# Heavy units and pairs spread to units 48 and 66, masks by four additions, own sums by one product, attention with negated scores

## What was changed

`LIGHT_AFTER` puts the last heavy unit at index 47 in place of 45 (counted from 0), with 30 light units ahead of it in place of 28. `PAIR_AT` takes the scores of the pairs at units 27 to 66 in place of 28 to 64. The masks are added four pairs at a time, with the sign turned. Queries are scaled by a negative factor, so the scores come negated, a minimum gives the negated top directly, and two small VectorE operations of each pair fall away; the pairs of `b` also lose the exponential of their missing sink. Heads are copied for two pairs at a time. The sums of squares of the core's own tokens are no longer products of their own over a doubled copy of `x`, but are spread from the sums of all tokens by one small product.

```diff
 HEAVY = ("kb0", "vb0", "kb1", "vb1")
-LIGHT_AFTER = (1, 1, 1, 3) + (2,) * 12
+LIGHT_AFTER = (2, 1, 1, 2, 2, 3, 2, 2, 1, 2, 2, 3, 2, 3, 2, 3)
...
-PAIR_AT = tuple(range(28, 46, 3)) + tuple(range(46, 66, 2))
+PAIR_AT = (27, 33, 35, 38, 41, 44, 47, 48, 52, 54, 56, 58, 60, 62, 65, 66)
...
-                nc.gpsimd.tensor_copy(x_twice[:, ks, :, :], x[:, ks, None, 0:C].to_broadcast([P, X_KT, 2, C])).then_inc(
-                    x_doubled, 1)
                 nc.gpsimd.tensor_copy(x_own[:, ks, :], x[:, ks, 0:C]).then_inc(x_kept, 1)
...
-            for i in range(NPAIR):
-                nc.gpsimd.tensor_tensor(pair_bias(i), pair_bias(i), consts[:, MASK:MASK + pair_keys(i)],
-                                        ALU.add).then_inc(biases_masked, 1)
+            for i in range(0, NPAIR, GROUP):
+
+                keys = pair_keys(i)
+                both = four_biases(i)
+                mask = consts[:, None, MASK:MASK + keys].to_broadcast([P, GROUP, keys])
+                nc.gpsimd.tensor_tensor(both, mask, both, ALU.subtract).then_inc(biases_masked, 1)
...
             def exp_scores(i):
                 keys = pair_keys(i)
                 act.wait_ge(top_ready, i + 1)
-                A(prob[:, i % 2, 0:keys], prob[:, i % 2, 0:keys], ACT.Exp, bias=minus_top[:, i:i + 1],
-                  accum_out=row_sum[:, i:i + 1])
-                A(sink_exp[:, i:i + 1], sink_gap[:, i:i + 1], ACT.Exp).then_inc(exp_ready, 1)
+                ins = A(prob[:, i % 2, 0:keys], prob[:, i % 2, 0:keys], ACT.Exp, bias=minus_top[:, i:i + 1], scale=-1.0,
+                        accum_out=row_sum[:, i:i + 1])
+                if i < PAIRS:
+                    ins = A(sink_exp[:, i:i + 1], consts[:, SINK + i:SINK + i + 1], ACT.Exp, bias=minus_top[:, i:i + 1])
+                ins.then_inc(exp_ready, 1)
...
-                A(heads[0:C, i, C:P], bank[VALUES][0:C, 0:C], ACT.Copy)
-                A(heads[C:P, i, C:P], bank[VALUES][C:P, C:P], ACT.Copy).then_inc(heads_hi, 1)
+                A(heads[0:C, i - 1:i + 1, C:P], two_pairs()[0:C, :, 0:C], ACT.Copy)
+                A(heads[C:P, i - 1:i + 1, C:P], two_pairs()[C:P, :, C:P], ACT.Copy).then_inc(heads_hi, 1)
...
-            def mean_x():
+            def pick_x():
                 dve.wait_ge(x_summed, X_PARTS)
-                pick(x_ss[:, 0:1], ROW_T, C, two[:, 0:C])
                 pick(x_ss[:, 1:2], SCORES, P, ident)
                 pick(x_ss[:, 2:3], PROBS, P, ident)
-                V.tensor_scalar(x_ms[:], x_ss[:], 1.0 / D, EPS, ALU.mult, ALU.add).then_inc(x_ms_ready, 1)
+                V.tensor_scalar(x_ms[:, 1:3], x_ss[:, 1:3], 1.0 / D, EPS, ALU.mult, ALU.add).then_inc(x_picked, 1)
+
+            def mean_own():
+
+                dve.wait_ge(own_spread, 1)
+                V.tensor_scalar(x_ms[:, 0:1], bank[ROW_T][:, 0:1], 1.0 / D, EPS, ALU.mult, ALU.add).then_inc(x_ms_ready, 1)
 
             def head_view(tile):
...
+                dve.wait_ge(biases_masked, i // GROUP + 1)
                 if i >= 2:
                     dve.wait_ge(prob_turned, i - 1)
-                start = consts[:, SINK + i:SINK + i + 1] if i < PAIRS else NEG
+                start = minus_sink[:, i:i + 1] if i < PAIRS else -NEG
                 V.tensor_tensor_reduce(out=prob[:, i % 2, 0:keys], in0=bank[SCORES][:, 0:keys], in1=pair_bias(i),
-                                       scale=1.0, scalar=start, op0=ALU.add, op1=ALU.max,
-                                       accum_out=top_logit[:, i:i + 1]).then_inc(scores_read, 1)
-                dve.wait_ge(scores_read, i + 1)
-                if i < PAIRS:
-                    V.tensor_tensor(sink_gap[:, i:i + 1], start, top_logit[:, i:i + 1], ALU.subtract)
-                else:
-                    V.memset(sink_gap[:, i:i + 1], NEG)
-                V.tensor_scalar(minus_top[:, i:i + 1], top_logit[:, i:i + 1], -1.0, None, ALU.mult).then_inc(top_ready, 1)
+                                       scale=1.0, scalar=start, op0=ALU.add, op1=ALU.min,
+                                       accum_out=minus_top[:, i:i + 1]).then_inc(top_ready, 1)
 
             def softmax_scale(i):
...
-                in_order(V.tensor_tensor(denom[:, i:i + 1], row_sum[:, i:i + 1], sink_exp[:, i:i + 1], ALU.add))
-                in_order(V.reciprocal(inv[:, i:i + 1], denom[:, i:i + 1]))
+                total = row_sum[:, i:i + 1]
+                if i < PAIRS:
+                    total = denom[:, i:i + 1]
+                    in_order(V.tensor_tensor(total, row_sum[:, i:i + 1], sink_exp[:, i:i + 1], ALU.add))
+                in_order(V.reciprocal(inv[:, i:i + 1], total))
                 V.tensor_scalar(prob[:, i % 2, 0:keys], prob[:, i % 2, 0:keys], inv[:, i:i + 1], None,
...
-                dve.wait_ge(heads_hi, i + 1)
-                V.tensor_tensor(heads[0:C, i, 0:C], bank[VALUES][0:C, 0:C], heads[0:C, i, C:P].bitcast(F32), ALU.subtract)
-                V.tensor_tensor(heads[C:P, i, 0:C], bank[VALUES][C:P, C:P], heads[C:P, i, C:P].bitcast(F32),
+                pairs = slice(i - 1, i + 1)
+                dve.wait_ge(heads_hi, i // 2 + 1)
+                V.tensor_tensor(heads[0:C, pairs, 0:C], two_pairs()[0:C, :, 0:C], heads[0:C, pairs, C:P].bitcast(F32),
+                                ALU.subtract)
+                V.tensor_tensor(heads[C:P, pairs, 0:C], two_pairs()[C:P, :, C:P], heads[C:P, pairs, C:P].bitcast(F32),
                                 ALU.subtract).then_inc(heads_ready, 1)
...
                     products(SCORES, x[:, k, 0:P], x[:, k, 0:P], k)
-                    products(PROBS, x[:, k, P:S], x[:, k, P:S], k)
-                pe.wait_ge(x_doubled, i + 1)
-                for k in range(i * X_KT, (i + 1) * X_KT):
-                    ins = products(ROW_T, x_twice[:, k, :, :].rearrange("p c d -> p (c d)"), x[:, k, 0:C], k)
+                    ins = products(PROBS, x[:, k, P:S], x[:, k, P:S], k)
                 ins.then_inc(x_summed, 1)
+
+            def spread_own():
+
+                pe.wait_ge(x_picked, 1)
+                M(bank[ROW_T][:, 0:1], two[0:C, :], x_ss[0:C, 1:2], start=True, stop=True).then_inc(own_spread, 1)
 
             def sum_h(n):
...
                 if i:
-                    pe.wait_ge(scores_read, i)
+                    pe.wait_ge(top_ready, i)
...
-                dst = bank[VALUES][:, 0:P]
+                dst = two_pairs()[:, i % 2, :]
...
-        mask = np.where(np.arange(S) // C <= c, 0.0, NEG).astype(np.float32)
+        mask = np.where(np.arange(S) // C <= c, 0.0, -NEG).astype(np.float32)
```

More of the change, by code:

```diff
@@ L186, in build @@
         x = at("x", [P, KT, S], o_1)
-        x_twice = at("x_twice", [P, KT, 2, C], o_1 + KT * S * 4)
         kT_b = at("kT_b", [P, PAIRS, S], o_1)
@@ L231, in build @@
         row_rs = sb("row_rs", [P, ROWS, 8])
-        top_logit = sb("top_logit", [P, NPAIR])
+        minus_sink = sb("minus_sink", [P, PAIRS])
         minus_top = sb("minus_top", [P, NPAIR])
-        sink_gap = sb("sink_gap", [P, NPAIR])
-        sink_exp = sb("sink_exp", [P, NPAIR])
+        sink_exp = sb("sink_exp", [P, PAIRS])
         row_sum = sb("row_sum", [P, NPAIR])
-        denom = sb("denom", [P, NPAIR])
+        denom = sb("denom", [P, PAIRS])
         inv = sb("inv", [P, NPAIR])
@@ L255, in build @@
         x_hi, x_lo, x_own_lo = sem("x_hi"), sem("x_lo"), sem("x_own_lo")
-        x_doubled, h_doubled = sem("x_doubled"), sem("h_doubled")
+        h_doubled = sem("h_doubled")
+        x_picked, own_spread = sem("x_picked"), sem("own_spread")
         x_kept, x_summed, x_ms_ready, x_rs_ready = sem("x_kept"), sem("x_summed"), sem("x_ms_ready"), sem("x_rs_ready")
@@ L262, in build @@
         rows_turned, rows_taken = sem("rows_turned"), sem("rows_taken")
-        scores_ready, scores_read, top_ready, exp_ready = (sem("scores_ready"), sem("scores_read"), sem("top_ready"),
-                                                           sem("exp_ready"))
+        scores_ready, top_ready, exp_ready = sem("scores_ready"), sem("top_ready"), sem("exp_ready")
         dve_step, prob_ready, prob_turned, probT_ready = (sem("dve_step"), sem("prob_ready"), sem("prob_turned"),
@@ L303, in unit_landed, with two_pairs @@
             return landed[u % SLOTS], 16 * sum(v not in TRIPLES for v in range(u % SLOTS, u + 1, SLOTS))
+        def two_pairs():
+            return bank[VALUES][:, 0:2 * P].rearrange("p (j q) -> p j q", j=2)
         def turned(b):
@@ L314, in pair_bias, with four_biases @@
             return bias[:, i * P:(i + 1) * P] if i < PAIRS else bias[:, BIAS_B + n * S:BIAS_B + (n + 1) * S]
+        def four_biases(i):
+            keys = pair_keys(i)
+            start = i * P if i < PAIRS else BIAS_B + (i - PAIRS) * S
+            return bias[:, start:start + GROUP * keys].rearrange("p (n s) -> p n s", n=GROUP)
         def row_banks(b):
@@ L399, in _ @@
             nc.gpsimd.memset(minus_half[:], -0.5).then_inc(power_ready, 1)
+            nc.gpsimd.memset(qT[:], 0.0).then_inc(queries_cleared, 1)
```

(37 more changed lines are left out.)

## The program it belongs to

```python
xn = rms_norm(h, norm_mix_g[l])
proj = xn @ w_in[l]
q_a, k_a, v_a, q_b, k_b, v_b, g_a, g_b = jnp.split(proj, offsets, axis=-1)
o_a = mixer_a(q_a, k_a, v_a, q_norm_a[l], k_norm_a[l], sink_a[l], t5_bias)
o_b = mixer_b(q_b, k_b, v_b, q_norm_b[l], k_norm_b[l], rel_bias_b[l])
merged = jax.nn.sigmoid(g_a) * (o_a @ w_branch_a[l]) + jax.nn.sigmoid(g_b) * (o_b @ w_branch_b[l])
h = h + merged @ w_out[l]
hn = rms_norm(h, norm_ffn_g[l])
h = h + (jax.nn.silu(hn @ w_ffn_gate[l]) * (hn @ w_ffn_up[l])) @ w_ffn_down[l]
...
logits = jnp.where(valid, logits + bias, NEG)
probs = jax.nn.softmax(jnp.concatenate([logits, sink_logit], axis=-1), axis=-1)[..., :-1]   # mixer_a
probs = jax.nn.softmax(logits, axis=-1)                                                     # mixer_b
```

## Baseline

| what | value |
|---|---|
| median of 3 runs | 678.39 us |
| profiled execution, its own time | 682.1 us |
| its span on the slowest core (core 2) | 680.1 us |
| spans of the eight cores | 673.3 to 680.1 us |
| busy TensorE products, VectorE, ScalarE, GpSimd | 581.9, 531.0, 477.4, 57.0 us |
| moved by DMA | 222.76 MB, mean 328 GB/s |

### One profiled run, no edit

The page is one execution under the profiler, slowest core; times in us unless marked ns, Lnnn a source line. Parts: engine busy times, 40 slices in busy tenths (PEclk is TensorE's granted clock), DMA queues, the critical chain, the costliest instruction groups (busy, mean ns, idle before and its releaser), DMA issues.

```text
span 680.1 us, 6781 instructions; the slowest of 8 cores (673.3 to 680.1 us)
## 1 busy us (share of the span) xinstructions
PE 581.9 (86%) x2578; PEld 445.1 (65%) x2578; DVE 531.0 (78%) x456; ACT 477.4 (70%) x455; POOL 57.0 (8%) x50
## 2 busy tenths in 40 slices
PE   4998998999999998789788887878888778778796
PEld 4986876787876766567566565656565556555474
DVE  3967777788899999888777787777687777777796
ACT  4656667678799999666777666766667766667675
POOL 2403096120000000000001000000000000000000
PEclk9999999999999999989889898897979998978999
DMA  8999999999999999999999999999999999999993
GB/s 257 323 335 341 331 345 332 338 330 330 310 313 315 339 336 342 337 335 334 333 337 329 344 333 340 340 335 341 338 340 333 344 332 340 341 347 329 334 337 132
DMA packets 20336, 222.76 MB, mean 328 GB/s; under 512 B 2256, under 2 KB 2512, under 8 KB 3920
## 3 DMA queue, kind: packets, MB, share of 16 engines
q1 hardware_dynamic: 20304, 222.33, 97.4%
HBM read 222.06 MB, written 0.26 MB: 327 GB/s over the span
## 4 chain that ended last, share of the span: by engine, by line
DMA 39%; PE 29%; DVE 16%; ACT 8%; POOL 4%; issue 4%; ACTq 0%; SPq 0%; POOLq 0%
DMA raw<-w_triples 33%; DVE w_lo L635 14%; PE bank L868 8%; ACT w_hi L454 6%; PE bank L864 6%; DMA raw<-w 5%; PE bank L884 3%; PE bank L885 3%; PE bank L890 3%; POOL bias L428 3%; PE bank L800 2%; PE bank L959 2%; DMA x<-xT 1%; DVE prob L686 1%; POOL row_rs L409 0%
## 5 line engine op out<-in xcount | busy, mean ns | idle before, releaser
L635 DVE TENSOR_TENSOR w_lo<-raw,w_hi 128x2048 fp32r<-128x2048 f32 (+1 forms) x211 | 472.0, 2266 | 115.8 <-ACT w_hi L454 114.4
L454 ACT ACTIVATE w_hi<-raw 128x2048 fp32r<-128x2048 f32 (+1 forms) x211 | 392.3, 1885 | 150.7 <-DMA raw<-w_triples 107.4
L868 PE MATMUL bank<-w_lo,h_in 128*128 128x512 f32 x352 | 109.1, 435 | 24.6 <-DVE w_lo L635 23.6
L864 PE MATMUL bank<-w_hi,h_in 128*128 128x512 f32 x352 | 106.4, 427 | 14.7 <-ACT w_hi L454 12.6
L868 PEld LDWEIGHTS bank<-w_lo,h_in 128*128 128x128 f32 x352 | 68.6, 205 | 56.8 <-DVE w_lo L635 43.4
L864 PEld LDWEIGHTS bank<-w_hi,h_in 128*128 128x128 f32 x352 | 68.2, 204 | 35.1 <-ACT w_hi L454 12.0
L959 PEld LDWEIGHTS bank<-consts,sums 128*128 128x128 f32 x352 | 49.0, 205 | 27.4 <-ACT sums L535 16.4
L959 PE MATMUL bank<-consts,sums 128*128 128x64 f32 x352 | 49.1, 286 | 18.4 <-ACT sums L535 12.5
L868 PE MATMUL bank<-w_lo,xs 128*128 128x512 f32 x192 | 53.8, 402 | 4.4 <-DVE w_lo L635 3.7
L864 PE MATMUL bank<-w_hi,xs 128*128 128x512 f32 x192 | 55.8, 412 | 0.0
L884 PE MATMUL bank<-w_hi,xs 128*128 128x512 f32 (+1 forms) x144 | 54.4, 382 | 0.0
(11 more groups left out here) (111 smaller groups left out, 449.4 us busy)
## 6 DMA issues: line engine op xcount, KB each, us to landing
raw<-w_triples SPq DMA_DIRECT2D x39, 3072.0 KB, 17.1
raw<-w SPq DMA_DIRECT2D x88, 1024.0 KB, 14.9
raw<-w SPq DMA_DIRECT2D x6, 512.0 KB, 16.2
x<-xT SPq DMA_DIRECT2D x4, 512.0 KB, 9.3
bias<-biases SPq DMA_DIRECT2D x1, 1536.0 KB, 19.1
consts<-small SPq DMA_DIRECT2D x1, 278.0 KB, 2.9
out<-outT SPq DMA_DIRECT2D x2, 128.0 KB, 9.2
```

The costliest lines, as they stand in the source:

```text
L454: A(w_hi[:, u % HI_SLOTS, cs], raw_unit(raw, u)[:, cs], ACT.Copy).then_inc(hi_ready, 1)
L635: V.tensor_tensor(raw_unit(w_lo, u)[:, cs], raw_unit(raw, u)[:, cs], w_hi[:, u % HI_SLOTS, cs].bitcast(F32), ALU.subtract).then_inc(lo_rea ...
L864: M(bank[b.acc][:], operand(b, tile0 + q), hi[:, q * COLS:(q + 1) * COLS], start=tile0 + q == 0, stop=False)
L868: ins = M(bank[b.acc][:], operand(b, tile0 + q), lo[:, q * COLS:(q + 1) * COLS], start=False, stop=u == b.last and q == UNIT_KT - 1)
```

## Timing with the edit

Run time went up by 2.0%.

The changed kernel took 688.83 us (median of four executions, 687.64 to 694.03), the kernel before 678.6 us (median of four, 676.62 to 697.56), 1.5% less; the ratio of the executions that the comparison counts is 1.0201, 95% interval 1.017 to 1.0231. It leaves out executions in which only a part of the cores was slowed, and the 697.56 us of the kernel before, but it keeps those in which all eight were, and the two executions of the changed kernel that it counts are of that kind. That 697.56 us is the one execution of the kernel before that came on record only with the changed kernel's result, beside the three known ahead of it, and it is longer than all four of the changed kernel.

A forecast was written before the change was run, and what follows sets the result against it. The stream of weights was taken to bound the kernel. Backlog falls by about 4 us, so two thirds of the 3.5 us shortfall, 2.4 us, goes: 678.4 - 2.4 = 676.0 us, range 673.6 to 678.6 us.

The forecast's parts named there:

- The stream bounds the kernel, and its shortfall of 3.5 us is the most that can be won: From 160 to 220 us the weight stream runs below 335 GB/s; regaining that, 3.5 us, is the most the change wins.
- A light unit costs TensorE 1.85 us, so two more of them ahead of the last heavy unit cut the backlog: Before the last heavy unit, each light unit gives back about 1.25 us against the supply; two cut TensorE's backlog about 2.5 us.
- The shorter start, by the own sums taken from the sums of all tokens, is worth nothing, since the slots are still filling: At the start, dropping the own sums saves time while the slots are still filling; counted as nothing.
- Four additions for the masks win 1 to 2 us: Between 90 and 120 us TensorE idles 2.5 us; four larger mask additions with less fixed cost win 1 to 2 us.
- The removed VectorE steps of each pair help in 200 to 220 us: In 200 to 220 us, where VectorE is busy 19.5 of 20 us, removing its steps helps; no separate size given.
- The pairs at units 65 and 66 move the shortfall to 220 to 250 us: Strongest way to a loss: late pairs move the shortfall to 220 to 250 us, half larger, about 680.5 us; slower 0.07.

## Afterwards

### Why the prediction was wrong

The forecast was 676.0 us, 0.35% faster; 688.83 us was measured, 1.5% slower by the medians and 2.0% by the executions that the comparison counts. The main cause is not in the work that the change moves or saves, but in TensorE's clock. In all four executions TensorE's granted clock was cut on at least two cores, to means of 0.87 to 0.93 over the kernel. In the traced one it fell to 0.81 on all eight cores from 11 to 17 us on and stayed there to about 177 us on six and 300 us on two, and the transfers, which set the end, fell to a mean of 268 GB/s between 120 and 160 us where the kernel before had 334. The lost and regained transfer time adds to 10.5 us of the 11.1 us by which the two traces' mean spans differ. In an execution where only cores 0 and 1 were cut, they took 685 us and the six others 667 to 671 us.

Where both kernels ran on one chip the forecast's direction came out, and about its size: the changed kernel was 0.5% faster on each of three chips, two with the clock at full in the first 220 us and one with it lowered for both kernels. On the chip where this was traced with the clock at full only about half of the gain arose where it was forecast, so the nearness of the sizes is in part luck.

*The stream bounds the kernel, and its shortfall of 3.5 us is the most that can be won.* That the stream bounds held; that the shortfall is all there is to win held only in part. The stretch meant is 160 to 220 us. With the clock at full its shortfall went from 2.8 to 1.1 us (mean of eight cores, at 337 GB/s, on one chip), and the ratio to the kernel before was 0.9952, 0.9954 and 0.9953 on three chips, which is 3.2 us. The first of these figures accounts for half of the second; the rest lies in other stretches, which the forecast took to be full (of the two traces on that chip, 2.7 us apart in mean span, 0.6 us between 550 and 650 us and 0.3 between 220 and 260).

*A light unit costs TensorE 1.85 us, so two more of them ahead of the last heavy unit cut the backlog.* This is the step that failed. The number was read at a granted clock of 1.00 and carried over as if it belonged to the instruction. At 0.81 a light unit took 2.10 us and a heavy one 6.3 us in place of 5.5; over 16 heavy and 30 light units that is 16 x 0.8 + 30 x 0.25 = 20 us more work up to the last heavy one, against the 2.5 us that the new order gives back. The prediction read TensorE as full from 160 to 220 us (in the last 20 us it was busy for 17.95), but gave its clock no chance to differ.

*The shorter start, by the own sums taken from the sums of all tokens, is worth nothing, since the slots are still filling.* Mis-sized. This way of taking the own sums alone, put into the kernel before, gave a ratio of 0.9957 on a chip with a full clock, 2.9 us. The slots do fill, but TensorE begins the first unit earlier (at 18.6 us in place of 21.9 on core 2 of the first two traces) and the lead reaches 160 to 200 us: there the eight cores had 334 and 321 GB/s, where the kernel before had 317 and 309 to 313 in its two traces, which are not from that chip. The rest of the change without the own sums gave 0.9962, and all of it 0.9952. With intervals of 0.002 either way the parts seem not to add, as if they drew on the same shortfall. On the chip with the lower clock the own sums alone gave only 0.9984, with an interval that reaches 1.0004.

*Four additions for the masks win 1 to 2 us.* The additions fell from 21.7 to 11.8 us, but TensorE's idle time between 90 and 120 us did not: with the clock at full it was 4.0 us in place of 2.5 on core 2, now in waits for VectorE's low parts. What the masks alone bring was not run.

*The removed VectorE steps of each pair help in 200 to 220 us.* Not seen: with the clock at full VectorE stays busy for 19.4 of 20 us there, and the mean rate is 333.9 GB/s where the kernel before had 333.6. The low 322 GB/s that the forecast read was its slowest core's; its eight cores had 334.

*The pairs at units 65 and 66 move the shortfall to 220 to 250 us.* This way to a loss was not seen: the mean rate from 220 to 260 us is 337 GB/s in the changed kernel on two chips with the clock at full up to 220 us. (Its price, half of 3.5 us more, would end at 680.2 us and not at the 680.5 given.)

What stays open is why all four of the first executions met the cut. That the shorter start makes it likelier is not excluded: the kernel before with the new own sums alone showed it in two of five executions on a chip where the kernel before had none in fifteen. Against it stand the 26 later executions of the whole change on three chips, of which none took over 685.2 us, while of the 67 of the kernel before on these chips four took 693 to 700 us. The one execution of the kernel before that came on record with the first four of the changed kernel took 697.56 us, longer than any of them; its clock is not on record. A trace of the kernel before with its clock cut from the start was not obtained. The nearest is that of the kernel before with the new own sums alone, at a clock of 0.84 to 0.86 from 20 to 60 us and at 274 to 295 GB/s from 120 to 200 us. It fell 13.4 us of transfers short of 337 GB/s between 120 and 220 us, the changed kernel on the same chip 12.3, so the loss under a low clock does not come with the new order of units.

### What to carry to other kernels

Read the granted clock of a stretch before taking an instruction's time from it: a schedule in which one engine needs 9.2 us of a supply of 9.3 us is gone when that engine's clock falls to 0.81 and it needs 10.5 us, so such a stretch needs slack or the forecast a second case. Compare two kernels only in executions that share a chip and an hour; here 1.02 became 0.995 when they did. An execution of the kernel before that sits 19 us above its fellows, as the 697.56 us did, is a sign to look at the clock first. Savings that feed one shortfall are counted once, however many parts bring them.

### What the hardware showed beyond expectation

In these runs the cut of the granted clock falls on pairs of cores, or on several of them at once: cores 0 and 1 alone (0.912 and 0.913), 2 and 3 alone (0.909 and 0.894, with 0.946 to 0.959 on the others), 4 and 5 alone (0.910 and 0.908), or 6 and 7 held at 0.81 to 300 us after 4 and 5 were free at 180. It does not always follow from a full TensorE: on two chips the eight cores kept 1.00, but for short dips, through the first 220 us of nearly unbroken products.

The cut costs less than its ratio. At 0.81 the clock is lower by a factor of 1/0.81 = 1.23, but four products of 512 columns took 1.05 us in place of 0.92, a factor of 1.14. Why is not shown.

A second, shorter fall came after idle time. Core 2 of the changed kernel's first trace (time, length, busy PE, PEld, DVE, ACT, POOL; clock, DMA share, GB/s):

```profile
14.00:16.00 2.00, 1.44 (x13) 1.22 (x11) 1.83 (x5) 0.89 (x3) 0.00 (x0) 0.92 1.05 356
16.00:20.00 4.00, 1.43 (x11) 1.46 (x12) 2.14 (x3) 2.56 (x2) 0.00 (x0) 0.81 1.03 346
20.00:24.00 4.00, 4.00 (x21) 3.76 (x20) 3.86 (x11) 2.66 (x2) 0.00 (x0) 0.55 0.97 344
24.00:60.00 36.00, 36.00 (x151) 30.45 (x151) 24.26 (x16) 19.64 (x16) 4.62 (x3) 0.81 1.00 338
```

TensorE had ended its first sums and stood idle for 3.13 us before the first unit; after that, from 20 to 24 us, its clock had a mean of 0.55, close to the lower of its two levels, 1.2 GHz, and then went back to 0.81, not to 1.00. The kernel before, with its longer sums, has no idle stretch there on this core. It did not follow every such gap: core 0 of the kernel before with the own sums alone was idle for 2.37 us there and kept 1.00.
